# Up projection by seven block products for eight, with weight sums on GpSimd and gated rows through DRAM

**Profiler page.** The page is one execution under the profiler, slowest core; times in us unless marked ns, Lnnn a source line. Parts: engine busy times, 40 slices in busy tenths (PEclk is TensorE's granted clock), DMA queues, the critical chain, the costliest instruction groups (busy, mean ns, idle before and its releaser), DMA issues. The chain is left out here.

```text
span 2502.6 us, 45866 instructions
## 1 busy us (share of the span) xinstructions
PE 2478.8 (99%) x19829; PEld 2458.6 (98%) x19829; DVE 1219.4 (49%) x2031; ACT 645.8 (26%) x877; POOL 127.1 (5%) x157
## 2 busy tenths in 40 slices
PE   8999999999999999999999999999999999999997
PEld 8999999999999999999999999999999999999997
DVE  6824554647324465553355424453354534544346
ACT  7422222223223352222122212222122211222124
POOL 0010101001111030000000000000000000000004
PEclk9999999999999999999999999999999999999998
DMA  7332423332522333222232222322223232222223
GB/s 287 109 116 76 117 86 107 90 121 80 222 85 91 130 82 96 90 85 93 76 99 88 86 93 77 101 86 86 84 86 100 77 98 80 89 98 85 92 78 118
DMA packets 69739, 252.74 MB, mean 101 GB/s; under 512 B 8520, under 2 KB 12952, under 8 KB 68272
## 3 DMA queue, kind: packets, MB, share of 16 engines
q1 hardware_dynamic: 64160, 224.16, 27.8%
q0 software_dynamic: 5248, 25.71, 3.1%
q10 hardware_dynamic: 144, 0.05, 0.0%
HBM read 240.80 MB, written 9.09 MB: 100 GB/s over the span
## 5 line engine op out<-in xcount | busy, mean ns | idle before, releaser
L998 PE MATMUL ps_out<-a_hi,w_hi 128*128 128x272 f32 x4704 | 976.6, 289 | 0.9 <-DVE w_lo L1410 0.9
L998 PE MATMUL ps_out<-a_lo,w_hi 128*128 128x272 f32 x4704 | 974.3, 289 | 0.0
L998 PE MATMUL ps_out<-a_hi,w_lo 128*128 128x272 f32 x4704 | 974.0, 289 | 0.0
L998 PEld LDWEIGHTS ps_out<-a_hi,w_hi 128*128 128x128 f32 x4704 | 736.9, 188 | 5.1 <-issue 4.1
L998 PEld LDWEIGHTS ps_out<-a_hi,w_lo 128*128 128x128 f32 x4704 | 737.2, 188 | 0.0
L998 PEld LDWEIGHTS ps_out<-a_lo,w_hi 128*128 128x128 f32 x4704 | 737.1, 188 | 0.0
L676 ACT ACTIVATE w_hi<-w_raw 128x1024 fp32r<-128x1024 f32 x402 | 410.9, 1050 | 692.0 <-PE ps_out L998 675.9
L1410 DVE TENSOR_TENSOR w_lo<-w_raw,w_hi 128x1024 fp32r<-128x1024 f32 x402 | 481.6, 1229 | 136.7 <-ACT w_hi L676 129.5
L1445 DVE TENSOR_TENSOR x_t<-ps_out,x_t 128x544 f32<-128x544 f32 x112 | 81.0, 723 | 407.0 <-PE ps_out L998 404.6
L998 PE MATMUL ps_out<-h_hi,w_hi 128*128 128x272 f32 x1280 | 265.3, 289 | 0.4
L998 PE MATMUL ps_out<-h_lo,w_hi 128*128 128x272 f32 x1280 | 265.0, 288 | 0.0
(11 more groups left out here) (369 smaller groups left out, 1538.7 us busy)
## 6 DMA issues: line engine op xcount, KB each, us to landing
w_raw<-in_wall SPq DMA_DIRECT2D x406, 512.0 KB, 3.8
x_t<-in_x SPq DMA_DIRECT2D x4, 1088.0 KB, 9.5
x_t<-in_x POOLq DMA_DIRECT2D x4, 1088.0 KB, 9.8
kc_t<-in_k_cache POOLq DMA_DIRECT2D x1, 4096.0 KB, 23.6
vc_t<-in_v_cache POOLq DMA_DIRECT2D x1, 4096.0 KB, 13.6
rows<-gate_rows POOLq DMA_DIRECT2D x4, 816.0 KB, 7.1
out_y<-x_t SPq DMA_DIRECT2D x6, 544.0 KB, 3.1
c_smp<-in_c_smp POOLq DMA_DIRECT2D x4, 512.0 KB, 7.6
```

What stands on the lines that cost most here:

```text
L998: ins_ = nc.tensor.matmul(out_bank(o, k)[:, 0:n[1]][:, ::-1], w, a[:, c, m:m + n[1]][:, ::-1], start=first and t == 0, stop=last and t == 2)
```

**Starting point.**

| what | value |
|---|---|
| time, median of 3 runs | 2502.49 us (2502.46 to 2502.6) |
| span of the profiled execution | 2502.6 us |
| its own time | 2502.6 us |
| TensorE matmul (PE) busy | 2478.8 us, 99% of the span, 19829 instructions |
| VectorE (DVE) busy | 1219.4 us, 49% |
| ScalarE (ACT) busy | 645.8 us, 26% |
| GpSimd (POOL) busy | 127.1 us, 5% |
| DMA | 252.74 MB, 101 GB/s mean |

**Computes.**

```python
D_MODEL, D_FF = 2048, 5504
def causal_dwconv(x, prefix, w):
    xx = jnp.concatenate([prefix.astype(x.dtype), x], axis=1)
    y = xx[:, 0:t] * w[0]
    for j in range(1, k):
        y = y + xx[:, j:j + t] * w[j]
    return y, xx[:, -(k - 1):]

def conv_ffn(hn, w_up, w_fconv, w_down, prefix):
    up = hn @ w_up                                  # (tokens, 2 * D_FF)
    up_c, state = causal_dwconv(up, prefix, w_fconv)
    g, u = jnp.split(up_c, 2, axis=-1)
    return (jax.nn.silu(g) * u) @ w_down, state

# in the layer: x = x + mixers; x = x + cross attention;
ffn, ffn_st = conv_ffn(rms_norm(x, norm_ffn), w_up, w_fconv, w_down, ffn_prefix)
x = x + ffn                                         # then a final rms_norm
```

**Modification.** The up projection of a chunk is seen as a 2 x 2 block matrix (gate and up rows, two halves of the 2048 features) times a 2 x 2 block matrix (two halves of the features, two halves of the tokens). Strassen's scheme (in its form with shared sums) computes it with seven block products in place of eight. The four weight sums of a chunk are made on GpSimd; the sums of activation blocks are made once, in the cross-attention output stage and just behind it. Products gather in PSUM banks; ScalarE takes snapshots of partial sums, VectorE joins them. GpSimd scales the joined rows into `ext`, ScalarE does the first tap of the convolution and VectorE the other two. Gated rows go to DRAM (`hidden_d`); the down projection runs after all 43 chunks, in three passes over 16 outputs, and reads them back. `x_t` is kept in DRAM (`x_mid`) meanwhile, because the space holds weight buffers. The matmuls that kept TensorE warm ahead of the last stage are left out.

The diff, cut to its core:

```diff
+KH = KD // 2
+NPROD = 7
+P_B11, P_NT1, P_NT2, P_B21, P_T3, P_B22, P_T4 = range(NPROD)
+PART_SLOT = (2, 0, 1)
+R_A11, R_A21, R_A22, R_A12 = range(4)
...
+        parts = at("parts", R_AH, [P, 6, 2, KH, TH], F32R)
+        part_b22 = at("part_b22", R_X, [P, 2, KH, TH], F32R)
+        d_in = at("d_in", R_AH, [P, 6, 2, 4, T])
+        d_part = at("d_part", R_AH, [P, 6, 2, 4, T], F32R)
+        raw_far = at("raw_far", R_X + TG, [P, RING, UB * P])
...
+        def raw_of(n):
+
+            q, i = divmod(n, NPROD)
+            raw = raw_set(q)
+            return {P_B11: raw[:, R_A11, :], P_NT1: pair_sum[:, :], P_NT2: raw[:, R_A11, :], P_B21: raw[:, R_A12, :],
+                    P_T3: raw[:, R_A21, :], P_B22: raw[:, R_A12, :], P_T4: raw[:, R_A22, :]}[i]
...
+            def keep_hidden(c):
+                sp.wait_ge(h_prod, 2 * (c + 1))
+                sp.dma_start(hidden_d[c, :, 0:SEQ], cv[0][:, 0:SEQ]).then_inc(h_out, 16)
+                sp.dma_start(hidden_d[c, :, SEQ:T], h_smp[:, :]).then_inc(h_out, 16)
+
+            def hidden_block(b):
+
+                g = DOWN_AT[b]
+                sp.wait_ge(h_out, 32 * (4 * b + 4))
+                sp.dma_start(d_in[:, g, 1, :, :], hidden_d[4 * b:4 * b + 4].rearrange("c p t -> p c t")).then_inc(hb_in[g], 16)
...
+            def add_1(q):
+
+                landed_part(q, R_A21)
+                landed_part(q, R_A22)
+                if q:
+                    pool.wait_ge(part_lo, NPROD * (q - 1) + P_NT1 + 1)
+                    pool.wait_ge(sum2, q)
+                else:
+                    pool.wait_ge(half_used, 2 * (U_FFN - 2))
+                nc.gpsimd.tensor_tensor(pair_sum[:, :], raw_set(q)[:, R_A21, :], raw_set(q)[:, R_A22, :],
+                                        ALU.add).then_inc(sum1, 1)
+
+            def add_3(q):
+
+                landed_part(q, R_A11)
+                pool.wait_ge(sum1, q + 1)
+                nc.gpsimd.tensor_tensor(raw_set(q)[:, R_A21, :], raw_set(q)[:, R_A11, :], raw_set(q)[:, R_A21, :],
+                                        ALU.add).then_inc(sum3, 1)
+
+            def add_2(q):
+
+                pool.wait_ge(part_lo, NPROD * q + P_B11 + 1)
+                pool.wait_ge(sum3, q + 1)
+                nc.gpsimd.tensor_tensor(raw_set(q)[:, R_A11, :], pair_sum[:, :], raw_set(q)[:, R_A11, :],
+                                        ALU.add).then_inc(sum2, 1)
+
+            def add_4(q):
+
+                landed_part(q, R_A12)
+                pool.wait_ge(part_lo, NPROD * q + P_B21 + 1)
+                pool.wait_ge(sum2, q + 1)
+                nc.gpsimd.tensor_tensor(raw_set(q)[:, R_A12, :], raw_set(q)[:, R_A11, :], raw_set(q)[:, R_A12, :],
+                                        ALU.add).then_inc(sum4, 1)
+
+            def scale(c, k):
+
+                pool.wait_ge(joined, 3 * c + (2 if k else 3))
+                if k:
+                    pool.wait_ge(snap, 4 * c + 4)
+                if c:
+                    pool.wait_ge(u_conv if k else g_conv, c)
+                    pool.wait_ge(st_done, c)
+                nc.gpsimd.tensor_tensor(ext[k][:, 2:2 + SEQ], c_out_t[k][:, 0:SEQ], rstd[:, 0:SEQ],
+                                        ALU.mult).then_inc(scaled, 1)
...
+                if k == KH:
+                    pool.dma_start(x_mid[:, 0:KH, :], x_t[:, 0:KH, :]).then_inc(x_kept[0], 16)
+                if k == 12:
+                    add_1(0)
+                if k == 13:
+                    add_3(0)
+                if k == 14:
+                    add_2(0)
+            pool.dma_start(x_mid[:, KH:KD, :], x_t[:, KH:KD, :]).then_inc(x_kept[1], 16)
+            add_4(0)
...
+            for q in range(1, JF + 1):
+                if q == JF:
+                    pool.wait_ge(product, NPROD * (JF - 1) + P_B22 + 1)
+                    for n in range(4):
+                        pool.dma_start(x_t[:, 4 * n:4 * n + 4, :], x_mid[:, 4 * n:4 * n + 4, :]).then_inc(x_back[n], 16)
+                scale(q - 1, 0)
+                scale(q - 1, 1)
+                if q < JF:
+                    add_4(q)
+                if q + 1 < JF:
+                    add_1(q + 1)
+                    add_3(q + 1)
+                    add_2(q + 1)
...
+            def part_split(n):
+
+                q, i = divmod(n, NPROD)
+                s = part_slot(n)
+                if n < 3:
+                    act.wait_ge(half_used, 2 * (U_FFN - RING + (s + 2) % RING + 1))
+                else:
+                    act.wait_ge(product, n - 2)
+                if i in (P_B11, P_B21, P_T4):
+                    r = {P_B11: R_A11, P_B21: R_A12, P_T4: R_A22}[i]
+                    act.wait_ge((far_in if q % 2 else landed)[r], part_landed(q, r))
+                else:
+                    act.wait_ge({P_NT1: sum1, P_NT2: sum2, P_T3: sum3, P_B22: sum4}[i], q + 1)
+                nc.scalar.activation(w_hi[:, s, :], raw_of(n), ACT.Copy).then_inc(part_hi, 1)
...
+                k = m % KH
+                if m < KH:
+                    square_x(O_O, S_FFN, Index(m))
+                    copy_hi(parts[:, 4, 0, k, :], x_t[:, m, 0:TH], gain(m)).then_inc(early_hi, 1)
+                    act.wait_ge(t_sum, k + 1)
+                    copy_hi(t1s[:, k, :], t1s[:, k, :], gain(m)).then_inc(early_hi, 1)
+                    act.wait_ge(early_hi, 3 * k + 2)
+                    copy_hi(parts[:, 5, 0, k, :], t1s[:, k, :], -1.0).then_inc(early_hi, 1)
+                else:
+                    act.wait_ge(evacuated, O_O + m + 1)
+                    act.wait_ge(mid_lo, k)
+                    act.wait_ge(mid_in, 2 * k)
+                    copy_hi(nb[:, 2:4, :].rearrange("p a t -> p (a t)"), x_t[:, m, :], gain(m)).then_inc(b2_in, 1)
+                    square_x(O_O, S_FFN, Index(m))
+                    act.wait_ge(mid_in, 2 * k + 1)
+                    copy_hi(parts[:, 0:3, 0, k, :], nb[:, 0:3, :]).then_inc(mid_hi, 1)
...
+                take_c21(c)
+                prefix(c)
+                part_split(n + 1)
+                snap_1(q)
+                tap_0(c, 0)
+                part_split(n + 2)
+                snap_5(q)
+                tap_0(c, 1)
+                part_split(n + 3)
+                snap_6(q)
+                silu(c)
+                part_split(n + 4)
+                keep_state(c)
+                part_split(n + 5)
+                if not last:
+                    part_split(n + 6)
+                    part_split(n + 7)
...
+            def multiply(q, i, bank, fresh=False):
+
+                n = NPROD * q + i
+                s = part_slot(n)
+                t = part_of(i)
+                out = bank_of(q, bank)
+                pe.wait_ge(part_hi, n + 1)
+                pe.wait_ge(part_lo, n + 1)
+                for k in range(KH):
+                    if q == 0:
+                        x_part(i, k)
+                    wh, wl = w_hi[:, s, P * k:P * k + P], w_lo[:, s, P * k:P * k + P]
+                    for j, (w, a) in enumerate(((wh, 0), (wh, 1), (wl, 0))):
+                        mm = nc.tensor.matmul(out[:, ::-1], w, t[:, a, k, :][:, ::-1], start=fresh and k == 0 and j == 0,
+                                              stop=k == KH - 1 and j == 2, skip_group_check=not fresh)
+                mm.then_inc(product, 1)
+
+            for q in range(JF):
+                if q >= 2:
+                    pe.wait_ge(snap, 4 * (q - 2) + 4)
+                elif q == 0:
+                    pe.wait_ge(evacuated, O_O + KD - 1)
+                multiply(q, P_B11, "A", fresh=True)
+                if q >= 2:
+                    pe.wait_ge(joined, 3 * (q - 2) + 3)
+                multiply(q, P_NT1, "C", fresh=True)
+                if q == 0:
+                    sum_squares(S_FFN)
+                pe.wait_ge(snap, 4 * q + 1)
+                multiply(q, P_NT2, "A")
+                if q == 0:
+                    pe.wait_ge(evacuated, O_O + KD)
+                if q >= 2:
+                    pe.wait_ge(joined, 3 * (q - 2) + 1)
+                multiply(q, P_B21, "B", fresh=True)
+                pe.wait_ge(snap, 4 * q + 3)
+                multiply(q, P_T3, "A")
+                pe.wait_ge(snap, 4 * q + 2)
+                multiply(q, P_B22, "C")
+                pe.wait_ge(joined, 3 * q + 2)
+                multiply(q, P_T4, "A")
...
+                dve.wait_ge(evacuated, O_O + m + 1)
+                k = m % KH
+                if m < KH:
+                    tt(t1s[:, k, :], x_t[:, m, 0:TH], x_t[:, m, TH:T], ALU.add).then_inc(t_sum, 1)
+                    dve.wait_ge(early_hi, 3 * k + 1)
+                    stt(parts[:, 4, 1, k, :], x_t[:, m, 0:TH], gain(m), parts[:, 4, 0, k, :], ALU.mult,
+                        ALU.subtract).then_inc(early_lo, 1)
+                    dve.wait_ge(early_hi, 3 * k + 3)
+                    stt(parts[:, 5, 1, k, :], t1s[:, k, :], -1.0, parts[:, 5, 0, k, :], ALU.mult,
+                        ALU.subtract).then_inc(early_lo, 1)
+                else:
```

(274 more changed lines are left out.)

318 lines of the change are left out of this document (216 added, 102 removed).

**Estimate beforehand.** The prediction took TensorE to bound the kernel in the up projection: 2502 - 129 (matmuls saved) + 24 (cross-attention output) + 3 (return to the down projection) + 5 (late chunks) = 2405 us, range 2380 to 2452 us.

**Outcome.** Slower: a run takes 7.7% more time than it did.

The kernel became slower: 2697.41 us (median of four runs, 2692.61 to 2699.62) against 2502.55 us, a ratio of 1.0774 with a 95% interval of 1.0759 to 1.079. The profiled execution has a span of 2695.0 us.

What follows compares the result with a forecast made beforehand.

Steps and rivals of the forecast that it cites:

- the seams: Cross-attention output stage: weight splits 14 us and waiting weight sums some 10 more; return to the down projection 3 us.
- late chunks: Up projection: an allowance of 5 us over the whole kernel for chunks that run late.
- The saving: Up projection: seven block products for eight drop 1032 of 8256 matmuls, worth 129 us at one every 125 ns.
- the price of GpSimd beside VectorE: Up projection chunk: VectorE at about half pace during overlap, leaving room for 14.5 us of its work in 21 us.
- The way to the other side: Up projection: GpSimd and VectorE exclude each other, 27 us a chunk, about 2660 us; chance of slower 0.11.

**Why the prediction was wrong.**

The prediction was 2405 us, from 2502 - 129 for the matmuls saved, + 24 + 3 at the seams, + 5 for late chunks. It measured 2697 us.

**The saving was right.** Seven products for eight drop 1032 of the 8256 matmuls of the up projection, 129 us at 125 ns each. With the weight sums moved from GpSimd to VectorE the kernel ran at that pace, 21.16 us a chunk, and took 2439.3 us, 0.974 of the kernel before.

**The step that failed** was the price of GpSimd beside VectorE. The prediction took one instruction of the kernel before, 0.97 us for 0.77 where it overlapped a GpSimd addition by 0.4 us, and read from it that VectorE goes at half pace there, so that 14 us of VectorE and 13 us of GpSimd fit into a chunk of 21 us with 5 us lost over the whole kernel. They do not share, they take turns: a VectorE instruction with two operands in SBUF waits until the GpSimd addition has ended, and the other way round. The same numbers say so when ends are compared in place of lengths. That GpSimd addition ended at 901.26 us and the VectorE instruction at 901.84, 0.58 us behind it and 0.19 us less than its own 0.77. In the changed kernel the taps of the convolution, 0.80 us alone, end 0.60 us behind a sum, 0.20 us less than their own length, although they took 2.88 and 2.80 us; at half pace they could have taken 1.6 us at most. An overlap of 0.4 us cannot tell half pace from a wait; one of 2 us can.

**The main cause of the outcome**: GpSimd's weight sums stop VectorE. In each chunk three sums in a row (2.4 to 2.9 us each) turned 2.8 us of VectorE's work into 9 us; the low part (the rest of the weights, which VectorE makes) of the fifth of the seven products came late, TensorE stood still for up to 4.3 us, 4.2 on average, and then ran most of that product at 1.2 GHz, which costs about 2 us more (in the chunk read, 24 matmuls took 5.11 us for 3.0). A chunk took 27.28 us for 21.16, and 42 x 6.12 = 257 us stand against the 5 us allowed. With the sums cut to 32 columns, all waits kept, the kernel took 2436.5 us; with fills of about the same length in their place, which write SBUF but do not read it, it took 2441.8 us and VectorE's instructions were back at 0.80 and 1.22 us. So it is neither the chain of buffers and joins nor GpSimd's own slowness, but its reading of SBUF beside VectorE. With two of the three sums held back behind that low part it took 2518.3 us in one run, and a chunk 23.00 us: the place of the collision made most of the loss, and the same work elsewhere still left the kernel 15 us over the kernel before.

**The way to the other side was named and priced too low in its chance.** "GpSimd and VectorE exclude each other, 27 us a chunk, 2660 us" met the mechanism; it was given 0.11. That its 27 us, the busy time of both engines added up, lies next to the measured 27.28 us is in part luck: the measured chunk is TensorE's 21.16 us, the wait of 4.2 us and about 2 us of slow matmuls, and with the same instructions in another order it was 23.00 us. Its 2660 us falls short of 2697 by what the forecast missed elsewhere as well, below.

**The seams were too cheap.** The seams are the start of the up projection and the return to the down projection. The first product starts at 957.8 us where the first matmul of the up projection started at 930.0 before: 28 us for the 24 forecast. But the first chunks lose more: with the sums on 32 columns the up projection still takes from 958.4 to 1889.0 us, 931 us where 7224 matmuls at 125 ns are 903. These 28 us the prediction had not counted, apart from the 5 us for late chunks. The longest wait among them in the changed kernel is 8.6 us, where the second product waits for the split of its weights, which stands behind the split of the last activation row in ScalarE's and VectorE's order. In the down projection TensorE waits 8.7 us at the return and 3.3 us once more, for the 3 us forecast: from the end of the up projection on, the changed kernel takes 35 us beyond 125 ns a matmul, where the kernel before took 25 from 930.0 us on, about 11 us more. Altogether the seams cost about 65 us in place of 27, and without the collisions the forecast would have missed by 34 us (2439 against 2405). The account closes: the changed up projection takes 957.8 to 2143.9 us, 283 us over 903, which is 257 for the collisions and, as what is left, 26 for the first chunks; with the 11 behind it, -129 + 28 + 257 + 26 + 11 = 193 us, and the spans differ by 2695.0 - 2502.6 = 192.4 us.

**What to carry to other kernels.**

Before work goes from VectorE to GpSimd, add VectorE's instructions with two SBUF operands and GpSimd's that read SBUF as if they ran on one engine, and look at what stands behind the longest run of GpSimd instructions. The sum is a warning and not a length: here it came to 25.1 us against TensorE's 21.0, and the chunk took 27.28 us in one order and 23.00 in another. A weight sum that takes GpSimd 2.37 us and VectorE 1.22 us was cheaper on VectorE, though that brought its load to 88%. In these runs a GpSimd fill, which only writes, did not lengthen VectorE's taps and low parts, and a GpSimd sum did not lengthen a VectorE join, which has one operand in PSUM. When an instruction is longer than usual, compare its end with the ends on the other engine, not its length with a pace.

**What the runs showed of the hardware.**

- Taking turns shows in three kinds of VectorE instructions with two SBUF operands: low parts (1.22 to 3.36 us), taps (0.80 to 2.88 us), and a product of 32 columns (0.18 to 2.36 us). VectorE's joins, with one operand in PSUM, keep 0.43 us beside a sum: at 1500.16 us in the kernel with two sums held back, while GpSimd's sum ran from 1499.19 to 1502.47.
- A sum of 1024 columns takes GpSimd 2.37 us and VectorE 1.22 us. The Trainium skill (GPSIMD Engine Reference, "4.1 Engine selection") gives about twice the time for two-input work on GpSimd; the traces agree.
- After an idle time of 4.3 us TensorE ran at the lower of its two levels (227 ns a matmul, granted clock 0.50 for 4.4 us in the chunk read, 0.92 over the stretch); with idle times of 0.8 us at most, twice a chunk, the granted clock stayed at 1.00. A wait of 4.2 us on average made a chunk 6.1 us longer, almost half more than its own length.
